# Output phase of the attention layers: loads of x tiles and rows released from the w_out quarters

### What is the reference?

```python
for l in range(4):
    mod = silu(c) @ w_mod[l] + b_mod[l]
    shift, scale, gate = split(mod, 3)
    h = rmsnorm(x, g_pre[l]) * (1 + scale) + shift
    if l % 2 == 0:
        # latent attention (8 heads) and band attention (8 heads), z from h @ w_in
        y = concatenate([oa, ob], -1) * silu(gate_path)      # (2048, 2048)
        y = y @ w_out                                        # the output phase
    else:
        y = (u * spatial_mix(v) * silu(gate_path)) @ w_out
    x = x + gate * rmsnorm(y, g_post[l])
```

### What does the change do?

SyncE no longer waits for quarter 2 of w_out before it issues x tile 0 (and so what stands behind it), nor for quarter 3 before it issues x tiles 1 and 2 (and so rowa and rowb behind them). The other waits stay: the last gate projection, the last product of probabilities and values, the last transposes, and the earlier store of the same rows of x. TensorE still waits for each quarter before it uses it. `q` is SyncE's queue.

```diff
                     elif l % 2 == 0:
                         if t == 0:
                             q.wait_ge(*at("fill", l, "gate", 15, 3))
-                            q.wait_ge(*at("wout", l, 2))
                         else:
-                            q.wait_ge(*at("wout", l, 3))
                             q.wait_ge(*at("pv", l, PV_END))
                             q.wait_ge(*at("yT", l, 15, 3))
                             q.wait_ge(*at("yT", l, 15, 2))
                             q.wait_ge(*at("yT", l, 15, 1))
```

### What does the profiler show before the change?

One profiled execution on the slowest core, in us unless ns is written; L12 is line 12 of the kernel. 1 busy time (PEld: TensorE's weight loads), 2 busy tenths in 40 slices (PEclk: granted clock), 3 DMA queues, 4 the chain that ended last, 5 costly groups with the idle time before them and its releaser, 6 DMA issues.

```text
span 4701.5 us, 80236 instructions; the slowest of 8 cores (4649.4 to 4701.5 us)
## 1 busy us (share of the span) xinstructions
PE 4286.1 (91%) x30838; PEld 2452.7 (52%) x31332; DVE 1634.4 (35%) x3147; ACT 1280.9 (27%) x2379; POOL 444.9 (9%) x448
## 2 busy tenths in 40 slices
PE   0377999999989899999999799999998999999998
PEld 0145777667634344444444577766773444544444
DVE  0562322333346326111365323133334643611133
ACT  1124553222323113000132355422232322300011
POOL 1011100000000001222001100000000000122200
PEclk9998999999999899999999899999999999999999
DMA  9967975542585788545857475553438665522643
GB/s 192 175 114 111 124 90 77 83 57 34 69 218 190 162 170 204 77 72 78 208 192 116 81 106 78 76 75 52 48 51 210 192 149 144 153 36 36 94 157 135
DMA packets 634119, 550.93 MB, mean 117 GB/s; under 512 B 419424, under 2 KB 565088, under 8 KB 609680
## 3 DMA queue, kind: packets, MB, share of 16 engines
q0 software_dynamic: 321760, 239.09, 37.0%
q1 hardware_dynamic: 311984, 306.66, 23.4%
HBM read 620.54 MB, written 100.76 MB: 153 GB/s over the span
## 4 chain that ended last, share of the span: by engine, by line
PE 81%; DMA 6%; SPq 4%; issue 2%; another core or an unknown queue 2%; DVE 2%; ACT 1%; POOL 0%; DVEq 0%; ACTq 0%; POOLq 0%
PE PS L958 19%; PE PS L882 11%; PE PS L992 9%; PE PS L997 9%; PE PS L865 9%; PE PS L974 6%; PE PS L897 5%; SPq L89 4%; PE PS L940 4%; PE PS L918 3%; DMA VR<-R 2%; PE PS L915 2%; PE PS L838 2%; PE PS L826 1%
## 5 line engine op out<-in xcount | busy, mean ns | idle before, releaser
L1062 ACT ACTIVATE R<-PS 128x512 bf16<-128x512 f32 (+3 forms) x1088 | 533.9, 494 | 961.5 <-DVE PS L1249 353.0
L958 PE MATMUL PS<-RG 128*128 128x512 bf16 x3011 | 676.1, 382 | 31.4 <-DMA RG<-ab_w_out 16.9
L882 PE MATMUL PS<-RG,W 128*128 128x512 bf16 x2276 | 566.5, 379 | 11.8 <-DVE RG L1197 3.6
L865 PE MATMUL PS<-W,RG 128*128 128x128 bf16 x8192 | 548.1, 220 | 6.8 <-DVE RG L1197 6.0
L865 PEld LDWEIGHTS PS<-W,RG 128*128 128x128 bf16 x8192 | 501.8, 98 | 84.2 <-issue 10.6
L958 PEld LDWEIGHTS PS<-RG 128*128 128x128 bf16 x3072 | 301.9, 98 | 396.7 <-issue 39.1
L992 PE MATMUL PS<-RG,W 128*128 128x512 bf16 x1996 | 460.4, 380 | 3.0 <-issue 0.3
L997 PE MATMUL PS<-RG,W 128*128 128x512 bf16 x2009 | 459.7, 379 | 2.1
L882 PEld LDWEIGHTS PS<-RG,W 128*128 128x128 bf16 x2368 | 226.7, 98 | 281.8 <-issue 66.4
L1343 DVE TENSOR_TENSOR RG<-PS,R 128x512 bf16<-128x512 f32 x128 | 88.5, 692 | 715.8 <-PE PS L997 698.9
L974 PE MATMUL PS<-W,RG 128*128 128x512 bf16 x1502 | 333.3, 380 | 2.2 <-issue 0.5
(11 more groups left out here) (145 smaller groups left out, 4400.1 us busy)
## 6 DMA issues: line engine op xcount, KB each, us to landing
W<-w_mod POOLq DMA_DIRECT2D x64, 1024.0 KB, 11.0
RG<-w_mod POOLq DMA_DIRECT2D x32, 1024.0 KB, 19.3
W<-ab_w_in POOLq DMA_DIRECT2D x64, 512.0 KB, 8.8
VR<-R SPq DMA_DIRECT2D x128, 256.0 KB, 4.0
R<-VR SPq DMA_DIRECT2D x32, 1024.0 KB, 4.8
W<-sg_w_in POOLq DMA_DIRECT2D x32, 1024.0 KB, 13.4
XB<-R SPq DMA_DIRECT2D x20, 1024.0 KB, 3.8
R<-XB SPq DMA_DIRECT2D x20, 1024.0 KB, 5.6
```

The lines of the kernel that those rows point to most:

```text
L865: ins = e.matmul(bank(b)[:, j * 128:(j + 1) * 128], H[:, kc, tile(4 * x + j)], gate_w(n)[:, kc, :], start=kc == 0, stop=kc == 15)
L882: ins = e.matmul(bank(b), qk_w(n, what)[:, k, :], rhs, start=k == 0, stop=k == one["count"] - 1)
L958: ins = e.matmul(bank(b), G[yr][:, n, tile(t)], wv, start=n == 0, stop=n == 15)
L1062: q.done(e.activation(out=ptb(x)[:, c0:c1], in_=bank(b)[:, c0:c1], func=AF.Exp, scale=(192.0 if n < 8 else 128.0) ** -0.5), "exp", l, x)
```

### How fast was the old version?

| | us |
|---|---|
| median of 3 runs | 4950.66 |
| lowest and highest of them | 4695.88, 5163.47 |
| profiled execution | 4702.99 |
| its span, slowest core (core 2) | 4701.5 |
| spans of the 8 cores | 4649.4 to 4701.5 |
| TensorE (PE) busy | 4286.1 (91%) |
| VectorE (DVE) busy | 1634.4 (35%) |
| ScalarE (ACT) busy | 1280.9 (27%) |
| L958 (the output phases' matmuls) in the chain that ended last | 19% |

### What happened to the run time?

Change in run time: +0.51%.

The change makes the kernel slower by 0.5%: the ratio of after to before is 1.0051, 95% interval [1.0028, 1.0074], which is 24 us of 4700 (13 to 35). The median of ten runs went from 4707.19 to 4731.34 us, and the profiled execution from 4702.99 to 4715.94 us. The ratio leaves out runs in which at least one half of the chip was slowed, and two of the three runs behind the earlier median of 4950.66 us were such runs.

What follows compares the result with a forecast made beforehand. The prediction took TensorE to be bound by the landing of w_out, not x; 4703 us plus 20 us (10 us later in each attention layer), nearly nothing given back, made 4723 us. It predicted 4722 us, range 4697 to 4755.

Steps and rivals of the forecast that it cites:

- the waits that went away released nothing on the path: Attention layers' output phase: TensorE is bound by w_out landing; x tiles are not waited for, so dropping SyncE's waits frees nothing.
- moved traffic is what costs, and the sign is slower: SyncE's loads: 4 MB more ahead of quarter 3's landing make it 10 us later in each attention layer, +20 us.
- the price of a MB: Quarter 3 of w_out: estimated 2.5 us of delay for each MB of SyncE loads landing beside it.
- which counts as no change: Whole kernel: 4723 us, 0.4% slower, was set down as no change; within 2% had chance 0.96.
- if the queues share better than I think, nothing changes at all: DMA queues in the output phase: with better sharing the time stays near 4700 us; no separate chance given.
- crowding out with some 50 us in each layer, TensorE coming back at its lower clock: SyncE's larger packets make both w_out quarters wait for all 6 MB: about 4800 us; slower by over 2%: 0.03.
- the start: SyncE, through with transposes at about 1289 us, can issue x tiles 1 and 2 up to 25 us earlier.
- nearly nothing is given back: Behind quarter 3: first store of x gets quieter queues, but TensorE's next wait hangs on VectorE's chain, which starts later too.

### Why was the prediction right in its cause and short in its price and verdict?

**The main cause.** TensorE needs quarter 3 of w_out and gets it later, as 4 MB that nobody was waiting for (x tiles 1 and 2 and the two rows for the next layer) are now served before it. Over both attention layers TensorE waited 15.4 us for w_out before and 38.8 us after (mean of the cores), 23.4 us more; the kernel is slower by 0.51% (0.28 to 0.74), or 24 us. Nothing caught up behind it: from TensorE's start on quarter 1 to its next tile it took 36.5 us in each layer before and 48.1 after. With only the wait for quarter 3 dropped, the wait was 38.4 us and the ratio 1.0065 [1.0035, 1.0095]; with only the wait for quarter 2 dropped, 14.1 us and 0.9984 [0.9959, 1.0009]; with both waits dropped but the two rows held back (2 MB of the 4), 27.0 us and 1.0024 [1.0011, 1.0037].

**Right: the waits that went away released nothing on the path.** The prediction said that x was not waited for. x tile 1 was issued 19 us earlier against TensorE's start on quarter 1, and VectorE's addition of it still began 0.17 us behind VectorE's own last step, before and after.

**Right: moved traffic is what costs, and the sign is slower.** The prediction put it at 4 MB more ahead of quarter 3, once in each attention layer. In layer 0 on core 2 the bytes moved until quarter 3 was there rose from 5.0 to 8.7 MB. What the Trainium skill says in "DMA: Bandwidth & Descriptors", section "Queues, rings and completion order", bears on this: each DMA engine takes its queues in turn, a packet at a time, so a load on SyncE's queue gets its share whether or not it is urgent. The trace agrees: in layer 0 on core 2 quarter 3 had been issued at about 1259.8 us (61.7 us before it landed), x tiles 1 and 2 only at 1292.70, and still quarter 3 landed 32.5 us after TensorE's start on quarter 1 instead of 22.9.

**Mis-sized: the price of a MB.** This is the step that failed first. The prediction took 2.5 us for each MB, from a quarter that took 14.5 us at best and quarter 3 that took 19.5 us beside 2 MB, and so 10 us in each layer and 20 in all. The runs with 2, 4 and 6 MB ahead gave 2.9 and 3.0 us for each further MB, 11.7 us in each layer, 23.4 in all. The two times it compared are not of one kind: 14.5 us is from issue to landing, 19.5 us from quarter 2's landing to quarter 3's. The run in which all six loads were held back isolates the first 2 MB, and they cost at least 3.5 us for each MB. The predicted 4722 us rest on the profiled 4703; with 23.4 for 20 they would have been 4726. The time alone could not tell the two prices apart (24 us, interval 13 to 35); the waits of the eight cores do.

**Wrong: "which counts as no change".** This is the other step that failed. The sum was a slowdown of 0.4%, and the prediction then set it aside as none. The measured interval, 0.28 to 0.74%, excludes no change: a small loss, but a real one. Nor was the recorded median of 4950.66 us a base: against it 4722 looks like a gain of 4.6% that the sum never claimed, and ten runs gave 4707.19 us before.

**Wrong as an alternative: "if the queues share better than I think, nothing changes at all".** The engines were busy throughout (share 1.15 before and 1.07 after, core 2, up to quarter 3's landing), and each further MB ahead was paid for with 2.9 to 3.0 us. An earlier start of x tile 0 and the row of the gate cost nothing measurable (wait 14.1 us against 15.4), with the same 2 MB ahead of quarter 3 as before.

**Wrong as an alternative: crowding out with some 50 us in each layer, TensorE coming back at its lower clock.** The wait grew by 12 us in each. The clock added nothing: over the stretch from quarter 3's landing to the next tile the granted clock was 0.86 before and after on core 2 in layer 0, between the 1.2 and the 2.4 GHz level, and the stretch took 14.39 and 14.03 us; over all cores and both layers it took 14.8 us before and 14.7 after.

**Off in a detail: the start.** The prediction had SyncE free to issue x tiles 1 and 2 up to 25 us earlier, right after its transposes. SyncE still waits there for the last transposes to land, 5.8 us, so they went out 3.7 us after TensorE's start on quarter 1. It made no difference to the bytes ahead.

**Right: nearly nothing is given back.** The first store of x met quieter queues, and VectorE's wait of 5.85 us for it is gone after the change (core 2, layer 0). But TensorE's next tile hangs on VectorE's chain behind quarter 3, for which it waited 5.59 us before and after, so the gain lies off the path.

### What carries over to other kernels?

Before a wait on a load is removed, ask who was waiting for what it held back: here nobody needed x early, and the wait kept 4 MB out of the way of the one load that TensorE stood idle for. A wait between two loads can be a priority, and its worth is the bytes that it holds back times the price of a MB in that stretch (2.9 us here). Holding back more need not gain: with all six loads behind quarter 3 the idle time moved to the row of the gate, 14.0 us less of one wait for 13.3 more of the other, and the ratio was 0.9988 [0.9975, 1.0001], not clear of no change.

### What did the runs show of the hardware?

From 2 to 6 MB the price is linear: 2, 4 and 6 MB ahead gave waits of 15.4, 27.0 and 38.8 us in two layers, though half of these bytes were x tiles, each partition with its own 8 KB, and half rows copied to 128 partitions.

A longer idle stretch of TensorE did not cost more clock than a short one, on average. The 31 matmuls of quarter 3 on core 2, in the second attention layer before and after the change, and in the first with the two rows held back:

```profile
3562.95 8.49 PE L958 MATMUL PS<-RG 128*128 128x512 bf16 x31 [7.92 <-DMA RG<-ab_w_out]
3572.11 9.51 PE L958 MATMUL PS<-RG 128*128 128x512 bf16 x31 [18.04 <-DMA RG<-ab_w_out]
1300.84 9.95 PE L958 MATMUL PS<-RG 128*128 128x512 bf16 x31 [15.35 <-DMA RG<-ab_w_out]
```

In the first layer they took 8.80 us after 8.94 us of idling (before) and 8.44 us after 18.49 us (the change). Single cases differ by more than 1 us, but not by how long TensorE was idle: over 8 cores and both layers, the stretch from quarter 3's landing to the next tile took 14.8 us (14.0 to 15.5) after waits of 6.2 to 9.4 us before, and 14.7 us (13.9 to 15.6) after waits of 16.9 to 21.3 us with the change. With all six loads held back the waits were 0.4 to 2.2 us where there was one, and the same matmuls took 7.07 us each time, at the full 2.4 GHz: on core 2 the granted clock had been 1.00 in the stretch ahead. So a wait of some us cost 1.4 to 2.9 us in the next 31 matmuls on core 2.

With all six loads issued within some 3 us, rowg (the row of the gate, 1 MB) was issued at 1289.64 and VectorE, which waited for it, began at 1304.21, 14.6 us later. SyncE's 1 MB reloads of x landed 5.6 us after issue in the median (core 2, kernel before). Whether rowg was slow for the company it was in or for its form, a row copied to 128 partitions, is not separated.
